# Axial attention: the products with the values behind each second head, and the last projection tile in thirds

## The edit

In `axial_attention`, the products of the set before stand behind each second head only: two key blocks in the sample part, and one in the prompt part. In `project_axial`, the last tile's normalization, turn and split are made in thirds (query heads 0 to 7, 8 to 15, the four key heads), each with its own semaphores, and the third batch of columns is copied out after the first two thirds are squared.

```diff
+    TOGETHER = 2
...
                             turn(tile, side, n)
-                            if before and n < nk // P:
-
-                                pv(*set_before(tile, side), n)
+                            if before and n % TOGETHER == TOGETHER - 1:
+                                steps = nk // P * TOGETHER // SET
+                                for k in range(n // TOGETHER * steps, n // TOGETHER * steps + steps):
+                                    pv(*set_before(tile, side), k)
```

```diff
+        END = TILES - 1
+        thirds = ((0, 0, AX_H // 2), (0, AX_H // 2, AX_H), (1, AX_H, HEADS))
...
# GpSimd
+                for n, (which, lo, hi) in enumerate(thirds):
+                    pool.wait_ge(third_ms, n + 1)
+                    pool.tensor_tensor(ms[:, 1, lo:hi], ms[:, 0, lo:hi], half[:, lo:hi], ALU.pow).then_inc(third_rms, 1)
...
# TensorE
                 def turn_qk(t, batch):
-                    if batch == 0:
+                    if t == END:
+                        pe.wait_ge(third_low, 2 + batch)
+                    elif batch == 0:
                         pe.wait_ge(parts_ready, t + 1)
...
# ScalarE, after the loop over the tiles
+                square_third(0)
+                square_third(1)
+                copy_chunk(END, 2)
+                square_third(2)
+                copy_q(END - 1, 0)
+                copy_q(END - 1, 1)
+                high_third(0)
+                high_third(1)
+                copy_q(END, 0)
+                high_third(2)
+                copy_q(END, 1)
...
# VectorE, after the loop over the tiles
+                mean_square_third(0)
+                mean_square_third(1)
+                tables(END)
+                rotate_third(0)
+                mean_square_third(2)
+                rotate_third(1)
+                low_third(0)
+                low_third(1)
+                rotate_third(2)
+                low_third(2)
```

More of the change, by code:

```diff
@@ L1508, in project_axial @@
         pairs = ((0, 0, AX_H), (1, AX_H, HEADS))
+        END = TILES - 1
+        thirds = ((0, 0, AX_H // 2), (0, AX_H // 2, AX_H), (1, AX_H, HEADS))
+        third_squared, third_ms, third_rms, third_rotated, third_high, third_low = (
+            c.sem(n) for n in ("third_squared", "third_ms", "third_rms", "third_rotated", "third_high", "third_low"))
         def heads(t):
@@ L1575, in _ @@
                         layer_norm_root(t + 2)
-                    if t:
+                    if 1 <= t < TILES:
                         head_norm_root(t - 1)
+                pool.wait_ge(rms_ready, END)
+                for n, (which, lo, hi) in enumerate(thirds):
+                    pool.wait_ge(third_ms, n + 1)
+                    pool.tensor_tensor(ms[:, 1, lo:hi], ms[:, 0, lo:hi], half[:, lo:hi], ALU.pow).then_inc(third_rms, 1)
             @block.tensor
@@ L1664, in high, with square_third, high_third @@
                     nc.scalar.activation(by_head[:, :, 0, :], heads(t), ACT.Copy).then_inc(high_ready, 1)
+                def square_third(n):
+                    which, lo, hi = thirds[n]
+                    act.wait_ge(copied, CHUNKS * END + n + 1)
+                    act.wait_ge(rotated, END)
+                    nc.scalar.activation(ra[:, lo:hi, :], heads(END)[:, lo:hi, :], ACT.Square).then_inc(third_squared, 1)
+                def high_third(n):
+                    which, lo, hi = thirds[n]
+                    act.wait_ge(third_rotated, n + 1)
+                    act.wait_ge(qkT_done, 2 * END)
+                    nc.scalar.activation(by_head[:, lo:hi, 0, :], heads(END)[:, lo:hi, :], ACT.Copy).then_inc(third_high, 1)
                 def copy_q(t, batch):
@@ L1682, in _ @@
                     nc.scalar.activation(wh[:, k, :], raw[k][:], ACT.Copy).then_inc(w_high, 1)
-                for t in range(TILES + 2):
-                    if t < TILES:
-                        copy_chunk(t, 0)
+                for t in range(TILES):
+                    copy_chunk(t, 0)
                     if t >= 2:
@@ L1689, in _ @@
                         high_x(t + 1)
-                    if t < TILES:
-                        copy_chunk(t, 1)
+                    copy_chunk(t, 1)
                     if t >= 2:
                         copy_q(t - 2, 1)
-                    if 1 <= t <= TILES:
+                    if t:
                         high(t - 1)
-                    if t < TILES:
+                    if t < END:
                         copy_chunk(t, 2)
                         square(t)
+                square_third(0)
[9 more added lines that the diff above has]
+                copy_q(END, 1)
             @block.vector
@@ L1726, in mean_square, with tables @@
                     nc.vector.tensor_scalar(ms[:, 0, :], ms[:, 0, :], 1.0 / DH, RMS_EPS, ALU.mult, ALU.add).then_inc(ms_ready, 1)
-                def rotate(t):
+                def tables(t):
                     v.wait_ge(rope_in[t % 2], 16 * (t // 2 + 1))
@@ L1732, in rotate @@
                         s.add(nc.vector.tensor_tensor(turned[:, n], norm2[:, n], table, ALU.mult))
+                def rotate(t):
+                    tables(t)
                     of = heads(t)
@@ L1773, in _, with mean_square_third, rotate_third, low_third @@
                 s.settle()
-                for t in range(TILES + 1):
+                def mean_square_third(n):
+                    which, lo, hi = thirds[n]
+                    v.wait_ge(third_squared, n + 1)
+                    s.link(nc.vector.tensor_reduce(ms[:, 0, lo:hi], ra[:, lo:hi, :], AX.X, ALU.add))
+                    nc.vector.tensor_scalar(ms[:, 0, lo:hi], ms[:, 0, lo:hi], 1.0 / DH, RMS_EPS, ALU.mult, ALU.add).then_inc(third_ms, 1)
+                def rotate_third(n):
+                    which, lo, hi = thirds[n]
+                    of = heads(END)[:, lo:hi, :]
+                    v.wait_ge(third_rms, n + 1)
+                    s.link(nc.vector.tensor_tensor(of, of, ms[:, 1, lo:hi].rearrange("p (h o) -> p h o", o=1).to_broadcast([P, hi - lo, DH]), ALU.mult))
+                    s.add(nc.vector.tensor_tensor(ra[:, lo:hi, :], of, turned[:, 0, which:which + 1, :].to_broadcast([P, hi - lo, DH]), ALU.mult))
+                    for axis in range(2):
+                        lo_d = axis * DH // 2
+                        mid, hi_d = lo_d + DH // 4, lo_d + DH // 2
+                        for b, e, x, y in ((lo_d, mid, mid, hi_d), (mid, hi_d, lo_d, mid)):
+                            s.add(nc.vector.tensor_tensor(rb[:, lo:hi, b:e], of[:, :, x:y],
+                                                          turned[:, 1, which:which + 1, b:e].to_broadcast([P, hi - lo, e - b]), ALU.mult))
+                    s.settle()
+                    nc.vector.tensor_tensor(of, ra[:, lo:hi, :], rb[:, lo:hi, :], ALU.add).then_inc(third_rotated, 1)
+                def low_third(n):
+                    which, lo, hi = thirds[n]
+                    v.wait_ge(third_high, n + 1)
+                    nc.vector.tensor_tensor(by_head[:, lo:hi, 1, :], heads(END)[:, lo:hi, :], by_head[:, lo:hi, 0, :].bitcast(F32), ALU.subtract).then_inc(third_low, 1)
+                for t in range(TILES):
                     if t + 2 < TILES:
```

## The computation

```python
def mixer_axial(x, w_in, q_norm, k_norm, w_out, ang_row, ang_col):
    q, k, v = jnp.split(x @ w_in, [C_Q, C_Q + C_KV], axis=-1)
    q = rms_norm(q.reshape(B, S, AX_HEADS, HEAD_DIM), q_norm)
    k = rms_norm(k.reshape(B, S, AX_KV_HEADS, HEAD_DIM), k_norm)
    ...                                    # rotary turn of q and k, by row and by column
    return blocked_attention(q, k, v) @ w_out

def attend(qi):                            # 128 queries at a time
    s = jnp.einsum('bqkgd,bskd->bkgqs', qi, k).astype(jnp.float32) * scale
    p = jax.nn.softmax(s, axis=-1).astype(v.dtype)
    return jnp.einsum('bkgqs,bskd->bqkgd', p, v)
```

## Where the time went without the edit

| | |
|---|---|
| median of 3 runs | 3653.29 us (3652.67 to 3654.38) |
| the profiled execution | 3651.85 us, span 3650.1 us |
| mean granted TensorE clock | 0.954 of full speed |
| TensorE matmul busy (whole span) | 3305.2 us, 91% |
| VectorE / ScalarE busy (whole span) | 2544.8 us, 70% / 2031.4 us, 56% |
| 1600 to 1890 us (projection) | TensorE busy 255.19 of 290 us |
| 1890 to 1930 us (end of projection, start of attention) | TensorE busy 13.21 of 40 us, granted clock 0.59 |
| 1950 to 2050 us (prompt part of attention) | TensorE busy 84.03, VectorE 74.42, ScalarE 79.40 of 100 us |
| 2160 to 2420 us (sample part of attention) | TensorE busy 260.00, VectorE 217.88, ScalarE 208.25 of 260 us |

### One profiled run, no edit

How to read it: one execution, slowest core, us unless ns; L and a number is a source line. 1 busy time by engine, 2 the same in 40 slices (tenths; PEclk the granted TensorE clock), 3 DMA queues, 4 the chain that set the end, 5 groups by cost and what they waited for, 6 DMA issues and landing times. The chain is left out here.

```text
span 3650.1 us, 51757 instructions
## 1 busy us (share of the span) xinstructions
PE 3305.2 (91%) x18872; PEld 2770.0 (76%) x18872; DVE 2544.8 (70%) x4025; ACT 2031.4 (56%) x2823; POOL 391.0 (11%) x309
## 2 busy tenths in 40 slices
PE   8995779599999999978987899999869999999993
PEld 7883468499999999966873456658769999999992
DVE  4988945776676766747766788875666676666765
ACT  3117942266666666643437788762246666666664
POOL 0000011111111111102210000001111111111102
PEclk9998989699999999998988999999879999999996
DMA  3001223577777777753322110013277787777864
GB/s 125 32 33 42 67 78 117 168 256 251 255 241 246 259 247 248 240 166 108 108 77 76 35 41 23 23 38 125 98 258 253 234 259 247 259 246 237 258 218 158
DMA packets 361095, 588.84 MB, mean 161 GB/s; under 512 B 17680, under 2 KB 284048, under 8 KB 359440
## 3 DMA queue, kind: packets, MB, share of 16 engines
q1 hardware_dynamic: 339728, 511.75, 41.7%
q0 software_dynamic: 14336, 50.34, 6.1%
q10 hardware_dynamic: 6912, 25.17, 1.7%
HBM read 505.42 MB, written 78.64 MB: 160 GB/s over the span
## 5 line engine op out<-in xcount | busy, mean ns | idle before, releaser
L1256 PE MATMUL h_ps<-xT,high 128*128 128x384 f32 x3584 | 1068.5, 360 | 2.7 <-DVE xT L1378 2.7
L1374 DVE TENSOR_TENSOR low<-raw,high 128x2048 fp32r<-128x2048 f32 x384 | 876.8, 2284 | 155.8 <-ACT high L1318 148.4
L1257 PE MATMUL h_ps<-xT,low 128*128 128x192 f32 x3584 | 906.7, 253 | 0.0
L1318 ACT ACTIVATE high<-raw 128x2048 fp32r<-128x2048 f32 x384 | 734.3, 1913 | 283.4 <-PE yp_ps L1289 176.2
L1257 PEld LDWEIGHTS h_ps<-xT,low 128*128 128x128 f32 x3584 | 686.4, 192 | 1.3
L1256 PEld LDWEIGHTS h_ps<-xT,high 128*128 128x128 f32 x3584 | 677.0, 189 | 5.0 <-issue 3.5
L1439 DVE TENSOR_TENSOR gate_up<-h_ps,cross 128x384 f32<-128x384 f32 x256 | 142.7, 558 | 298.8 <-ACT cross L1337 298.8
L1337 ACT ACTIVATE cross<-h_ps 128x384 f32<-128x384 f32 x256 | 125.6, 491 | 264.9 <-PE h_ps L1260 264.8
L200 DVE SCALAR_TENSOR_TENSOR cat<-glu,taps,cat 128x272 f32<-128x272 f32 (+33 forms) x480 | 256.7, 603 | 0.0
L1938 DVE TENSOR_REDUCE col<-s_ps 128x1 f32<-128x1024 f32 (+1 forms) x192 | 200.4, 1044 | 62.2 <-PE s_ps L1884 61.8
L1981 ACT ACTIVATE p<-s_ps,col 128x1024 f32<-128x1024 f32 (+1 forms) x192 | 186.5, 971 | 57.8 <-DVE col L1938 57.8
(11 more groups left out here) (254 smaller groups left out, 5943.3 us busy)
## 6 DMA issues: line engine op xcount, KB each, us to landing
raw<-moe_w_gate SPq DMA_DIRECT2D x128, 1024.0 KB, 5.3
raw<-moe_w_up SPq DMA_DIRECT2D x128, 1024.0 KB, 7.7
raw<-moe_w_down SPq DMA_DIRECT2D x128, 1024.0 KB, 7.0
rows_x<-x ACTq DMA_DIRECT2D x24, 512.0 KB, 2.6
rows_acc<-ax ACTq DMA_DIRECT2D x24, 512.0 KB, 2.7
r<-rows_acc SPq DMA_DIRECT2D x24, 512.0 KB, 5.9
rows_qT_parts<-q_turned SPq DMA_DIRECT2D x12, 1024.0 KB, 4.0
q<-rows_qT_parts SPq DMA_DIRECT2D x24, 512.0 KB, 3.8
```

Source lines behind the costliest of these rows:

```text
L1256: nc.tensor.matmul(ps, wh[:, n, k, :], xT[:, u, place(k), :, :].rearrange("p s n -> p (s n)"), start=(k == 0), stop=False)
L1257: nc.tensor.matmul(ps[:, 0:SLOTS], wl[:, n, k, :], xT[:, u, place(k), 0, :], start=False, stop=False)
L1318: nc.scalar.activation(split_view(high, at), piece_view(at), ACT.Copy).then_inc(high_ready, 1)
L1374: nc.vector.tensor_tensor(split_view(low, at), piece_view(at), split_view(high, at).bitcast(F32), ALU.subtract).then_inc(low_ready, 1)
```

## Forecast, written ahead of the run

TensorE was taken to bound the sample part, VectorE close behind. 3653 us, plus 34 for the sample part, minus 7 for the thirds, gave 3680, stated as 3679 us; 3662 to 3688 us for 8 in 10.

## On the chip

New time over old: 1.0066, so slower.

The changed kernel takes 3677.57 us (median of 6 runs, 3675.93 to 3681.01); the kernel before takes 3654.3 us beside it (6 runs). The ratio is 1.0066, with a 95% interval of 1.0053 to 1.0078: slower by 23 us. The profiled execution of after took 3681.01 us, the longest of its six, with a span of 3679.2 us; its granted clock is 0.954, as before.

What follows compares the result with a forecast made beforehand.

Steps and rivals of the forecast that it cites:

- The first head is held at 2.70 us by the maximum and the copy: Sample part, first head of each pair: VectorE holds the next transposes to 2.70 us, so TensorE idles some 0.7 us.
- The second head grows to 3.89 us, a pair to 6.59 us, 60 pairs to +34 us: Sample part: one more block of 0.89 us per second head; a pair takes 6.59 in place of 6.00 us, about +34 us.
- No work leaves: Sample part: the change moves value products from first heads to second heads and removes none of them.
- The thirds bring 7 us: End of the projection: of TensorE's 11.34 us wait for the last tile's split heads, an estimated 7 us goes.
- Nothing worth counting in the prompt part: Prompt part of the attention: half of the heads already wait on VectorE and ScalarE, so no effect worth counting.
- The other side: the second block is almost free and VectorE runs ahead, 3644 us: Sample part: pairs stay at 6.00 us or below, the thirds' 7 us remain, 3644 us; faster by over 0.2% given 0.12.

## Review

### Why the prediction was right

The kernel became 23 us slower, and the main cause is one wait: in the sample part TensorE waits for VectorE's copy out of the transpose banks 50.4 us in all, where it waited 6.4 us. That part grew by 34.30 us; the other changed parts gained 6.25 and 2.19 us. With the products put back to one block behind each head in the sample part alone, the wait is 6.4 us again and the kernel takes 3644.78 us; with two blocks kept in a row but transposes and copy made in halves, the wait is 16.7 us and it takes 3652.18 us. Halves with single blocks, the control, take 3642.85 us, only 1.9 us less than whole copies in that order.

- *The first head is held at 2.70 us by the maximum and the copy.* Right: the starts of its transposes and the next are 2.70 us apart in the trace of after, with 0.75 us of waiting, forecast as some 0.7 us. The engines run in program order, and the products had been the filler between the transposes of two heads: with them, TensorE had come back 3.00 us later, 0.3 us after the banks could be free.
- *The second head grows to 3.89 us, a pair to 6.59 us, 60 pairs to +34 us.* Right: 3.90 us, 6.60 us, and the sample part grew by 34.30 us. That the total fits so closely is in part luck: 60 times 0.59 us is 35.4 us, which the prediction put at about 34, and the last set in fact grew by 1 us less than the others.
- *No work leaves.* Right for the instructions, not for the time they take: TensorE is busy 9.4 us less in the sample part. Two blocks in a row take 1.86 us, where two single ones took 1.01 us each. The forecast had this in its sum, since it priced the second block at 0.89 us from an unbroken row, but did not call it a gain: the added waiting is 44.0 us (its 0.7 us in 60 pairs would be 42), and 9.4 us of it is given back. The Trainium skill, "TensorEngine Tiling (Array Packing)", under "Key Properties", says that changing the tiling mode drains TensorE; this trace fits that, as the products use tiles of 64 columns, and eight transposes followed by them take 0.96 to 1.00 us to the next start, where eight followed by scores take 0.79 us.
- *The thirds bring 7 us.* Right in kind, a little less in size: 6.25 us from the projection's last chunks to the first scores, and the wait for the last tile's heads falls from 11.34 to 5.20 us. The last transposes of the projection begin 7.06 us earlier; 0.81 us of that is lost before the first scores, which wait for the transfer of the queries. Of the whole time they show less: with the thirds alone the kernel takes 3649.74 us beside 3653.06 us, 0.9982 to 1.0001 of it.
- *Nothing worth counting in the prompt part.* This step failed, though by little. The change gains 2.19 us there, and against a kernel with the thirds alone the new order gains 3.9 us. The heads themselves change little: after the first set, eight heads take 14.9 to 15.4 us in the old order and 15.1 us in the new. Most of the difference, 1.6 of the 2.19 us, comes at the end of the part, from the transposes of its third-last head on. In the old order the 5.06 us ahead of the closing row of products held nothing but three heads' transposes and waits, with TensorE busy 1.89 us, and that row began at a lower clock. The busy times of the row (from to, length, then busy us of TensorE, its weight loads, VectorE, ScalarE, GpSimd, the granted clock, DMA), before, its beginning before, and after:

```profile
2050.90:2056.20 5.30, 5.24 (x17) 1.47 (x17) 0.01 (x1) 0.00 (x0) 0.00 (x0) 0.68 0.00 0
```

```profile
2050.96:2054.30 3.34, 3.34 (x8) 1.01 (x10) 0.00 (x0) 0.00 (x0) 0.00 (x0) 0.51 0.00 0
```

```profile
2045.40:2049.90 4.50, 4.50 (x23) 1.27 (x21) 0.69 (x1) 0.60 (x1) 0.00 (x0) 1.00 0.02 4
```

Four blocks took 5.2 us at a mean granted clock of 0.68, the first 3.34 us of them at the lower of the two levels (0.51 of full speed); in the new order, five took 4.4 us at 1.00. The prediction took no account of the clock there.

- *The other side: the second block is almost free and VectorE runs ahead, 3644 us.* It failed on both counts: two blocks in a row take 1.86 us where one takes 1.01 us, and VectorE can't run ahead of scores that TensorE makes in a fixed order; in the kernel after, it is idle 1.35 us for them before the maximum of each first head. The time of 3644 us is what the kernel takes when the sample part keeps its single blocks (3644.78 us).

That the wait is for the banks to come free was tested by halving what has to be free; the order of maximum and copy on VectorE, which sets when the copy starts, was not varied, so its share in the wait is read from the timeline and not shown by a run. The Trainium skill, "PSUM — Partial Sum Buffer", under "Summary: rules for kernel authors", says to read PSUM while matmuls run from a different bank, or at least a different quadrant; the kernel in halves fits it, since its halves are 512 fp32 columns, one bank each, and TensorE fills one (from 2208.49 us) while VectorE empties the other (2208.26 to 2208.94 us). What would follow from sharing a bank no run here shows.

### What to carry to other kernels

Here independent work between two uses of a single buffer was what hid the emptying of it. Before it is bundled to save switches, compare the shortest distance that the buffer's reader allows (here 0.20 us to the maximum, 1.14 for it, 1.21 for the copy and 0.15 to the next transposes, 2.70 us) with the work that is left in the thinned iteration (some 1.9 us): here an engine that was fully busy, with 3.00 us a head and so 0.3 us to spare, lost at once. If bundling is wanted, split the buffer first, and time the control with the split alone.

### What the runs showed of the hardware

- The closing products of the prompt part ran at a mean granted clock of 0.68 before the change and 0.57 with the thirds alone, and at 1.00 in all four kernels whose products were spread over the set. In the kernel before, the transposes just ahead of them waited 0.97 and 0.87 us each for a copy.
- A root on GpSimd over 128 partitions takes 3.53 us for 20 columns, 1.64 us for 8 and 1.38 us for 4, so a third is not a third of the price; two of the thirds together cost 3.24 us.
- Copying 1024 fp32 columns out of PSUM in two halves cost VectorE little more than in one piece: 0.68 us for each half and 1.21 us for the whole; with one block behind each head it is busy 329.81 us of the sample part with halves and 321.67 us with whole copies.
